# Expert rows found through a table of slots in DRAM, and the first pass's rows by one-hot products

**Profiler page.** How to read it: one execution, slowest core, us unless ns; L and a number is a source line. 1 busy time by engine, 2 the same in 40 slices (tenths; PEclk the granted TensorE clock), 3 DMA queues, 4 the chain that set the end, 5 groups by cost and what they waited for, 6 DMA issues and landing times.

```text
span 2584.7 us, 37991 instructions
## 1 busy us (share of the span) xinstructions
PE 2492.5 (96%) x15206; PEld 2012.9 (78%) x15206; DVE 1394.4 (54%) x2070; ACT 1006.2 (39%) x1382; POOL 211.6 (8%) x173
## 2 busy tenths in 40 slices
PE   8999999998999999999999999999998999999998
PEld 6888888876788887877768888877665888888885
DVE  5433446575543344566463323366655667666766
ACT  4222233345322222346342212233553555555552
POOL 1000010010100002200130000220002000000010
PEclk9999999999999999999999999999998999999999
DMA  4222223211222232320112322223114777777783
GB/s 154 105 106 82 107 85 118 69 39 49 102 104 103 82 110 69 110 98 34 66 66 97 114 82 105 90 79 113 50 44 157 264 272 286 269 269 271 277 309 135
DMA packets 52615, 332.13 MB, mean 128 GB/s; under 512 B 6689, under 2 KB 6817, under 8 KB 21025
## 3 DMA queue, kind: packets, MB, share of 16 engines
q1 hardware_dynamic: 45184, 310.60, 33.4%
q0 software_dynamic: 5888, 17.55, 2.1%
q10 hardware_dynamic: 1440, 2.57, 0.3%
HBM read 317.19 MB, written 12.98 MB: 128 GB/s over the span
## 4 chain that ended last, share of the span: by engine, by line
PE 86%; DVE 7%; ACT 4%; issue 2%; DMA 1%; POOL 0%; ACTq 0%; DVEq 0%; POOLq 0%
PE ps L2429 17%; PE ps L2430 17%; PE ps L2431 17%; PE ps L920 5%; PE ps L1554 3%; PE ps L1538 3%; PE ps L1556 3%; PE ps L1555 3%; PE ps L419 2%; PE ps L1593 2%; PE ps L1594 1%; PE ps L1595 1%; PE ps L1580 1%; PE ps L975 1%; PE ps L1010 1%
## 5 line engine op out<-in xcount | busy, mean ns | idle before, releaser
L2429 PE MATMUL ps<-xh,wh 128*128 128x512 f32 x1280 | 503.6, 393 | 28.9 <-DVE xl L2282 14.0
L2430 PE MATMUL ps<-xl,wh 128*128 128x512 f32 x1280 | 501.1, 391 | 0.0
L2431 PE MATMUL ps<-xh,wl 128*128 128x512 f32 x1280 | 501.0, 391 | 0.0
L2001 DVE TENSOR_TENSOR wl<-raw,wh 128x2048 fp32r<-128x2048 f32 (+3 forms) x137 | 330.5, 2413 | 155.2 <-ACT wh L1996 155.2
L1996 ACT CAST wh<-raw 128x2048 fp32r<-128x2048 f32 (+3 forms) x137 | 270.6, 1975 | 343.5 <-PE ps L2431 306.0
L1823 DVE TENSOR_TENSOR wml<-raw_m,wmh 128x2048 fp32r<-128x2048 f32 (+1 forms) x144 | 301.8, 2111 | 153.9 <-ACT wmh L1671 153.6
L1671 ACT CAST wmh<-raw_m 128x2048 fp32r<-128x2048 f32 (+1 forms) x144 | 255.0, 1772 | 204.5 <-PE ps L1538 118.0
L2429 PEld LDWEIGHTS ps<-xh,wh 128*128 128x128 f32 x1280 | 242.2, 189 | 85.7 <-issue 19.3
L2431 PEld LDWEIGHTS ps<-xh,wl 128*128 128x128 f32 x1280 | 242.1, 189 | 51.0
L2430 PEld LDWEIGHTS ps<-xl,wh 128*128 128x128 f32 x1280 | 242.3, 189 | 50.3 <-issue 0.5
L2429 PE MATMUL ps<-ah,wh 128*128 128x512 f32 x528 | 206.2, 391 | 0.0
(11 more groups left out here) (397 smaller groups left out, 4038.4 us busy)
## 6 DMA issues: line engine op xcount, KB each, us to landing
raw_m<-in_moe SPq DMA_DIRECT2D x104, 1024.0 KB, 5.9
raw<-in_ffn_up SPq DMA_DIRECT2D x65, 1024.0 KB, 4.8
raw_m<-in_moe SPq DMA_DIRECT2D x32, 768.0 KB, 4.5
raw<-in_in SPq DMA_DIRECT2D x20, 1024.0 KB, 4.9
raw<-in_ffn_down SPq DMA_DIRECT2D x12, 1536.0 KB, 6.5
raw<-in_ffn_down SPq DMA_DIRECT2D x12, 1280.0 KB, 5.5
raw<-in_cmp SPq DMA_DIRECT2D x8, 1024.0 KB, 4.8
raw<-in_out SPq DMA_DIRECT2D x8, 1024.0 KB, 4.8
```

The lines of the kernel that those rows point to most:

```text
L2001: nc.vector.tensor_tensor(wl[:, slot, 0:size], raw[:, slot, 0:size], wh[:, slot, 0:size].bitcast(F32), ALU.subtract).then_inc(lo_ready, 1)
L2429: nc.tensor.matmul(dst, hi_w, hi_x, start=(k == 0), stop=False)
L2430: nc.tensor.matmul(dst, hi_w, lo_x, start=False, stop=False)
L2431: return nc.tensor.matmul(dst, lo_w, hi_x, start=False, stop=(k == last_k))
```

**Old kernel.**

| | us |
|---|---|
| median of 3 runs (lowest, highest) | 2584.09 (2583.35, 2584.43) |
| span of the profiled execution | 2584.7 |
| TensorE busy (share) | 2492.5 (96%) |
| VectorE busy (share) | 1394.4 (54%) |
| ScalarE busy (share) | 1006.2 (39%) |
| GpSimd busy (share) | 211.6 (8%) |

**Computes.**

```python
def moe_swiglu(h, w_router, wg, wu, wd):
    logits = (h @ w_router).astype(jnp.float32)
    top_v, top_i = lax.top_k(logits, TOP_K)          # TOP_K = 2
    w_top = jax.nn.softmax(top_v, axis=-1)
    gate = jnp.sum(jax.nn.one_hot(top_i, N_EXPERTS, dtype=jnp.float32) * w_top[..., None], axis=-2)
    out = jnp.zeros_like(h)
    for e in range(N_EXPERTS):                       # 8 experts, hidden width 1408
        out = out + gate[..., e:e + 1].astype(h.dtype) * swiglu(h, wg[e], wu[e], wd[e])
    return out
```

**Patch.** Each chosen (token, expert) pair gets a slot, 640 per expert. A table of all slots lies in DRAM; a row holds the weight, the token's number, and the row of the result. Eight indirect DMAs on GpSimd's queue write the 1024 entries once. `find` reads the 160 rows of a pass into `found` with five DMAs, and the gather takes its indices from there. `index`, `choose` and `indices` are gone. The ranks take five wide products in place of fourteen narrow ones, with two products behind them whose result is not read. The first pass's rows come, already transposed, from 32 products of `xtok` and a one-hot `pick` of 160 columns. VectorE's first weight split moves ahead of the list of passes and the second behind two parts of `first_x`; the zero fill of `yin` moves behind the last layer norm.

```diff
@@ sp_moe
-            sp.wait_ge(e_gather, 32)
+            sp.wait_ge(e_xturn, 3)
@@ pool_moe
+            def find(unit):
+                rows = slot_units[bass.ds(unit, CAP // UNIT)].rearrange("a (b c) -> (a b) c", c=4)
+                pool.dma_start(found[:, 0], rows[0:P]).then_inc(e_found, 16)
+                for g in range(4):
+                    pool.dma_start(found[32 * g:32 * g + 32, 1], rows[P:CAP]).then_inc(e_found, 16)
             def gather_next(p):
-                pool.wait_ge(e_gidx, p + 2)
-                pool.wait_ge(e_xturn, p * 2 + 2)
+                unit = pool.value_load(plan[0:1, 2, bass.ds(p + 1, 1)], min_val=0, max_val=NE * ROOM // UNIT - CAP // UNIT)
+                pool.wait_ge(e_sidx, p + 1)
+                pool.wait_ge(e_xturn, p * 2 + 3)
+                pool.sem_inc(e_ready, 1)
+                find(unit)
+                pool.wait_ge(e_found, p * 80 + 160)
                 pool.sem_inc(e_ready, 1)
                 gather()
             pool.wait_ge(evac_done, len(sizes))
+            pool.wait_ge(n_bias, KD * (LN["ln1_1"] + 1))
             nc.gpsimd.memset(yin[:, 0, 0], 0.0).then_inc(y_zero, 1)
-            pool.wait_ge(e_gidx, 1)
+            pool.wait_ge(m_cleared, 16)
+            pool.wait_ge(m_slots, 1)
+            for tt in range(NT):
+                for c in range(2):
+                    pool.indirect_dma_start(slots_dram, bass.IndirectOffsetOnAxis(ap=slot_at[:, tt, c:c + 1], axis=0),
+                                            entries[:, tt, c], None).then_inc(m_entered, 16)
+            pool.wait_ge(m_entered, 16 * 2 * NT)
+            find(0)
             pool.wait_ge(rows_stored, 16 * NT)
-            gather()
@@ pe_moe
-            for tt in range(NT + 1):
-                for s in range(tt + 1 if tt < NT else NT):
-                    mm = nc.tensor.matmul(ps[:, 6, tt * NE:(tt + 1) * NE], upper if s == tt else ones, picked[:, s],
-                                          start=(s == 0), stop=(s == min(tt, NT - 1)))
+            counted = flat(picked)
+            nc.tensor.matmul(ps[:, 6, 0:(NT + 1) * NE], upper, counted, start=True, stop=False)
+            for tt in range(1, NT + 1):
+                mm = nc.tensor.matmul(ps[:, 6, tt * NE:(NT + 1) * NE], ones, counted[:, 0:(NT + 1 - tt) * NE], start=False, stop=(tt == NT))
             mm.then_inc(m_ranks, 1)
+            for _ in range(2):
+                nc.tensor.matmul(ps[:, 7], ident, consts[:, 0:S], start=True, stop=True)
-            def index(p):
-                pe.wait_ge(e_pick, p + 1)
...
-                for part in range(2):
                     for tt in range(NT):
-                        mm = nc.tensor.matmul(ps[:, 5, P + 4 * part:P + 4 * part + 4], pick[:, tt, part * P:(part + 1) * P],
-                                              pcol[:, tt], start=(tt == 0), stop=(tt == NT - 1))
-                mm.then_inc(e_index, 1)
+            def place_x(part):
+                for k in FIRST_PARTS[part]:
+                    at = (k - FIRST_PARTS[part][0]) * CAP
+                    for tt in range(NT):
+                        mm = nc.tensor.matmul(ps[:, part, at:at + CAP], xtok[:, tt, k * P:(k + 1) * P], pick[:, tt],
+                                              start=(tt == 0), stop=(tt == NT - 1))
+                mm.then_inc(e_xturn, 1)
-            index(0)
-            turn_x(0, 0)
-            turn_x(0, 1)
+            pe.wait_ge(e_pick, 1)
+            pe.wait_ge(m_rows, 8)
+            for part in range(3):
+                place_x(part)
@@ one_pass of PE
                 def turn_hidden(j):
                     pe.wait_ge(e_glu, p * 6 + (2 * j + 2))
-                    if j == 1 and not final:
-                        pe.wait_ge(e_next, p + 2)
...
-                    if n == 4 and not final:
-                        index(p + 1)
@@ act_moe
+            def first_x(part):
+                chunks = FIRST_PARTS[part]
+                act.wait_ge(e_xturn, part + 1)
+                src = ps[:, part, 0:len(chunks) * CAP].rearrange("p (k c) -> p k c", c=CAP)
+                ins = nc.scalar.copy(xg_tail[:, chunks[0]:chunks[-1] + 1], src[:, :, P:CAP])
+                if part == 2:
+                    ins.then_inc(e_xtail, 1)
+                nc.scalar.copy(xg_hi[:, chunks[0]:chunks[-1] + 1], src[:, :, 0:P]).then_inc(e_xhi, 1)
...
-            x_hi_part(0, 0)
-            x_hi_part(0, 1)
+            for part in range(3):
+                first_x(part)
@@ dve_moe
-            by_token = tables[:, :, :, 1].rearrange("p e t -> p t e")
...
+            for c in range(2):
+                ins = nc.vector.tensor_copy(entries[:, :, c, 0], pair[:, 2 + c])
             dve.wait_ge(m_ranks, 1)
...
-            choose(0, slice(0, 1), slice(0, 1))
+            before = ps[:, 6, 0:NT * NE].rearrange("p (t e) -> p t e", e=NE)
+            chain.then(nc.vector.scalar_tensor_tensor(rank_col[:], before[:, :, 0], 1.0, picked[:, 0:NT, 0], ALU.add, ALU.mult))
+            for tt in range(NT):
+                ins = nc.vector.tensor_scalar(pick[:, tt], iota[:, 1:CAP + 1], rank_col[:, tt:tt + 1], None, ALU.is_equal)
+            ins.then_inc(e_pick, 1)
+            home = rt[:, 5].rearrange("p (t e) -> p t e", e=NE)
+            chain.then(nc.vector.scalar_tensor_tensor(home, iota_b, float(ROOM), before, ALU.mult, ALU.add))
...
+            nc.vector.tensor_copy(slot_at[:], slot_f[:]).then_inc(m_slots, 1)
+            split(0, 0)
             chain.then(nc.vector.memset(plan_f[:], 0.0))
...
-            indices(0)
...
-            split(0, 0)
-            split(0, 1)
...
-            x_lo_part(0, 0)
-            x_lo_part(0, 1)
+            for part in range(3):
+                first_x(part)
+                if part == 1:
+                    split(0, 1)
@@ one_pass of DVE
                     dve.wait_ge(e_stored, p + 1)
-                    dve.wait_ge(e_next, p + 1)
-                    nc.vector.tensor_copy(cur[:], nxt[:, 0])
+                    dve.wait_ge(e_found, p * 80 + 80)
+                    nc.vector.tensor_copy(cur[:], found[:, :, 0])
+                    nc.vector.tensor_copy(nxt[:, 0], found[:, :, 2])
...
-                    if n == 3 and not final:
...
-                        choose(p + 1, bass.ds(row, 1), bass.ds(expert, 1))
-                    if n == 8 and not final:
...
-                        indices(p + 1)
```

More of the change, by code:

```diff
@@ L53 @@
 WIDE = 256
+ROOM = 640
+UNIT = 20
 TAIL = CAP - P
@@ L67 @@
 RAWS, SPLITS = 6, 3
-MTAB = (("iota", WIDE), ("upper", P), ("ones", P), ("iota8", NE), ("fold", NE), ("ids", NT), ("empty", 2), ("stretch", 2),
+MTAB = (("iota", WIDE), ("upper", P), ("ones", P), ("iota8", NE), ("fold", NE), ("entries", NT * 8), ("stretch", 2),
         ("shift", 2), ("router", KD * 32),
@@ L230, in build @@
             y_tail = sb("y_tail", [P, 256], on=moe)
-            pick = sb("pick", [P, NT, WIDE], on=moe)
+            pick = sb("pick", [P, NT, CAP], on=moe)
             mtab = sb("mtab", [P, sum(w for _, w in MTAB)], on=moe)
@@ L236, in build @@
             pair = sb("pair", [P, 4, NT], on=moe)
-            picked = sb("picked", [P, NT, NE], on=moe)
-            tables = sb("tables", [P, NE, NT, 2], on=moe)
-            ranks = sb("ranks", [P, BLOCKS * NE, NT], on=moe)
+            picked = sb("picked", [P, NT + 1, NE], on=moe)
             rank_col = sb("rank_col", [P, NT], on=moe)
-            pcol = sb("pcol", [P, NT, 4], on=moe)
-            gidx = sb("gidx", [P, 2], U32, on=moe)
+            slot_f = sb("slot_f", [P, NT, 2], on=moe)
+            slot_at = sb("slot_at", [P, NT, 2], U32, on=moe)
+            found = sb("found", [P, 2, 4], on=moe)
             sidx = sb("sidx", [P, 2], U32, on=moe)
-            nxt = sb("nxt", [P, 3, 2], on=moe)
+            nxt = sb("nxt", [P, 2, 2], on=moe)
             cur = sb("cur", [P, 2], on=moe)
@@ L247, in build @@
             match = sb("match", [1, 2, EXTRA, (BLOCKS - 1) * NE], on=moe)
-            plan_f = sb("plan_f", [1, 2, PLAN], on=moe)
-            plan = sb("plan", [1, 2, PLAN], I32, on=moe)
+            plan_f = sb("plan_f", [1, 3, PLAN], on=moe)
+            plan = sb("plan", [1, 3, PLAN], I32, on=moe)
             bn = sb("bn", [P, NT, 2, 6], on=moe)
@@ L252, in build @@
             onehot = sb("onehot", [P, 2, S], on=moe)
-            at_row = sb("at_row", [P, 3, 2], on=moe)
+            at_row = sb("at_row", [P, 2, 2], on=moe)
             mv = sb("mv", [P, NT, 4], on=moe)
@@ L1349, in build @@
         e_raw = [sem(f"e_raw{i}") for i in range(RAWS)]
[L1350 to L1354, removed]
+        e_hi, e_lo, e_done, e_pick, m_slots, e_found, e_gather, e_xturn, e_xhi, e_xlo, e_xtail = (sem(n) for n in (
+            "e_hi", "e_lo", "e_done", "e_pick", "m_slots", "e_found", "e_gather", "e_xturn", "e_xhi", "e_xlo", "e_xtail"))
+        e_silu, e_glu, e_turn, e_ghi, e_gtail, e_glo, m_entered, e_sidx, e_y_act, e_y_dve, e_scatter, e_stored = (sem(n) for n in (
```

(128 more changed lines are left out.)

**Estimate beforehand.** The prediction took TensorE to bound the expert stage, busy 69.8 of every 70 us. Its sum was 2584.1 - 11.8 - 5.5 = 2566.8 us; it predicted 2566.5 us, 8 in 10 between 2561.5 and 2573.5.

**After the run.** New time over old: 0.9939, so faster.

| | before | after |
|---|---|---|
| median of 4 runs, us | 2584.26 | 2567.45 |
| lowest to highest, us | 2583.35 to 2584.81 | 2566.60 to 2568.49 |
| ratio to before, 95% interval | | 0.9939 (0.9927 to 0.9951) |
| span of the profiled execution, us | 2584.7 | 2564.9 |
| TensorE busy, us (share) | 2492.5 (96%) | 2477.4 (97%) |

The change takes 16.8 us off.

The account below looks back on a forecast made before the run.

Parts of the forecast that it names:

- index products out of seven passes: Expert passes: sixteen records of index products, 1.68 us on TensorE's path, become needless seven times per run, saving 11.8 us.
- lead-in, router's first product to first expert product: Ahead of the first pass: fewer rank records, one-hot products taking 8.5 us; first expert product near 2002, 5.5 us earlier.
- first expert products at full clock: Start of the first pass: whether full clock lasts into it was called open, worth up to 2.8 us.
- The reads of the table and the gather stay hidden: Passes: DRAM reads and gather run on GpSimd's queue while TensorE works; a few microseconds more should stay hidden.
- margin before the change: Passes of the old kernel: the gather's result lay ready some 20 us before its transposes.
- The two filler products hold the clock: Lead-in, behind the ranks: two unread products keep TensorE busy across the gap, so full clock in the one-hot products is likely.

Follow-up runs that it names:

- run 14: Not a follow-up run: a verb and a count, TensorE had run 14 narrow rank products of 8 columns in the kernel before; no time of its own.

**Why the prediction was right.**

The prediction gave 2566.5 us as the likeliest time (its sum gives 2566.8); 2567.45 was measured. The main cause is that two stretches of TensorE's own path became shorter, and each gave about half. One is the lead-in to the first expert product (5.9 us) with the clock that it keeps (2.8 us); the other is the index products that left seven passes (8.4 us). The second half was taken away alone and put back alone: the kernel before without its index products took 8.1 us less, and the changed kernel with dead index products kept 6.2 us of its gain (its trace also lost 1.8 us to a fall of the clock in the last pass). The lead-in's half is read from the traces. The kernel before was traced twice, and the first trace has 0.9 us more in each middle pass than the second, for a cause that stays open. By the second one (2582.7 us) and the trace after (2564.9 us), the 17.8 us are made up so:

| term | forecast, us | measured, us |
|---|---|---|
| index products out of seven passes | 11.8 | 8.4 (7 x 1.20) |
| lead-in, router's first product to first expert product | 5.5 | 5.9 (30.49 to 24.60) |
| first expert products at full clock | up to 2.8, left out of the sum | 2.8 (8.43 to 5.67) |
| last pass and the stages ahead | 0 | 0.7 |

Point by point:

- *Index products are on TensorE's path, 1.68 us in each of seven passes.* Right in mechanism, but mis-sized in the sum: 1.20 us a pass (67.24 to 66.04 on average). Dead products put back into the changed kernel brought the middle pass back to 67.23 us on average. The missing 0.5 us is a new wait: TensorE now reaches the ninth weight item before VectorE has the item's low part, because VectorE first writes a 1.2 us one-hot that only the last pass reads. With that one-hot kept to the last pass the wait went, a middle pass took 65.44 us on average, and the kernel 2563.5 us, 0.9923 of before. The prediction took a TensorE busy 69.8 of 70 us as proof that nothing stood close behind it.
- *The reads of the table and the gather stay hidden.* Right. In the pass shown, the gather was issued by 2239.8 us, and its rows, which take 4.4 us to land, were not used before 2252.7. The Trainium skill, "DMA: Bandwidth & Descriptors", section "Rules for kernel authors", advises to issue a DMA early, compute, and wait for it late; the trace agrees, for none of TensorE's waits in the passes names the table or the rows. The prediction's margin before the change, some 20 us, was misread: the 128 rows lay ready some 10 us before the first transposes, and 20 us before the last ones.
- *The lead-in gets 5.5 us shorter.* Right, with its parts: 2 us from the ranks (3.3 to 1.3 us), and 8.86 us of one-hot products, forecast at 8.5, in place of the index products, gather and transposes. TensorE then waited 1.76 us for VectorE, which decided the start, as forecast.
- *The two filler products hold the clock.* Not borne out as the cause. The clock did stay at 1.00, and the first 24 expert products took 5.67 us instead of 8.43; all five traces with the new lead-in have full clock there, and none of the three with the old one. But in the one trace without the fillers the clock stayed at 1.00 too, through an idle 1.23 us, and the first expert product came 0.3 us sooner. What in the new lead-in keeps the clock is not shown. Before, TensorE idled 2.3 us behind the ranks, and again 5.6 us for the gather, and now it idles less than 1.8 us at a time; but the length of the idle stretches alone does not settle it, as the last section shows.

So the sum came out this close partly by luck: two errors nearly cancelled, 3.4 us too much for the passes and 2.8 us of clock left out. That the one-hot stood ahead of the ninth item's low part is shown by its removal.

**What to carry to other kernels.**

When work is taken off the bounding engine inside a loop, ask what stands next in line at that very place: here VectorE's order of work took back 0.5 of 1.7 us a pass, and leaving a piece of bookkeeping to the last pass, the only one that needs it, returned it. A busy share near 100% says that the engine was not waiting; it does not say how little has to be taken off before it waits. Small tables that are read once a pass can go through DRAM on an idle queue when the next use is many microseconds away; and before a difference between two traces is explained pass by pass, a second trace of the same kernel shows which of it belongs to the kernel.

**What was not expected of the hardware.**

Two executions of the same kernel differed by 0.9 us in each of six middle passes (68.13 and 67.24 us on average). Some 0.5 of it was a hole at the same place of the tail products, in the second to the eighth pass; one row of TensorE's weight loads there, in the timeline of the first trace of the kernel before:

```profile
2222.09 0.50 PEld L1538 LDWEIGHTS ps<-raw_m,xg_tail 128*32 128x32 f32 x19 [0.36 <-issue]
```

The weight loads stop for 0.36 us and the profile names no releaser. The second trace of that kernel and the traces of all the others lack it.

The clock was the other surprise. In the first trace of the kernel before, TensorE's last rank product ends at 1991.75 us, and the granted clock falls 1.2 us later, near 1993 (windows):

```profile
1992.50:1993.00 0.50, 0.00 (x0) 0.00 (x0) 0.43 (x4) 0.02 (x1) 0.00 (x0) 0.98 0.11 41
1993.00:1993.50 0.50, 0.00 (x0) 0.00 (x0) 0.50 (x3) 0.00 (x0) 0.00 (x0) 0.50 0.08 33
```

After the change an idle 1.76 us ahead of the first expert product left it at 1.00. So did an idle 2.71 us in the last pass of the second trace of the kernel before, where TensorE waits for a low part (TensorE's timeline, and windows):

```profile
2544.25 0.50 PE L1593 MATMUL ps<-wmh,gg_hi 128*128 128x512 f32 x1 [2.71 <-DVE wml L1823]
```

```profile
2541.00:2545.00 4.00, 1.29 (x6) 0.77 (x5) 4.00 (x4) 1.04 (x1) 0.00 (x0) 1.00 0.00 0
2545.00:2556.00 11.00, 11.00 (x59) 6.98 (x59) 5.27 (x4) 0.47 (x1) 0.00 (x0) 1.00 0.01 1
```

Behind an idle 2.51 us at the same place, in the changed kernel with dead index products, it did fall. So the length of an idle stretch does not by itself say whether the clock falls. What else decides is not shown here; ahead of the fall at 1993 us TensorE had run 14 narrow rank products of 8 columns, and ahead of the idle 1.76 us the 32 one-hot products of 160 columns.
